# Moving the overflow-block bookkeeping, two weight splits and a few small operations of a two-block transformer kernel

### Which function is being tuned?

```python
# 1024 tokens, width 1024, 64 experts in 8 groups, 2 experts for each token
g_logits = (xf @ w_group);  g_sel = argmax(g_logits)
e_logits = (xf @ w_expert).reshape(n_tok, 8, 8)[tok, g_sel]
top_p, top_i = lax.top_k(softmax(e_logits), 2)
expert_id = g_sel[:, None] * 8 + top_i
counts = segment_sum(ones, flat_e, 64)         # tokens of each expert
hid = silu(xb @ w1[e]) * (xb @ w3[e]);  y = hid @ w2[e]   # for each expert
x = x + sum over both experts of gate * y
x = rmsnorm(x, final_norm)
# second block, its start
mod = silu(c) @ w_ada + b_ada                  # six sections: shifts, scales, gates
h = rmsnorm(x, norm_mix_w) * (1 + sc_m) + sh_m
z, xbc, dt_raw, q, k, v = split(h @ w_in)
dt = softplus(dt_raw + dt_bias);  A = -exp(a_log)
```

### What does the change do?

Four things move; no arithmetic is added or dropped, but for one copy kept in place of another.

1. In `back_and_logits`, the last VectorE sums for the modulation stand behind the last tile's `channels_out` and no longer ahead of it.
2. In `router`, the overflow bookkeeping goes out; only the counts are copied from PSUM. `experts` runs it on VectorE behind the first two gathers' index copies and clears, and SyncE waits for it before it stores the block list.
3. The mixer's first two ring halves are split by ScalarE and VectorE at the end of `experts`, and no longer at the start of `mixer_projections`.
4. The split of the small `w_dt` weights and the exponential of `a_log` stand later in `mixer_projections`.

```diff
@@ back_and_logits, vector
                 scale(t)
-                mod.add(dve, 2 * t + 1, 2 * t + 2)
+                if t < TT - 1:
+                    mod.add(dve, 2 * t + 1, 2 * t + 2)
                 if t + 3 < TT:
                     add(0, t + 3)
-            mod.add(dve, 2 * TT, mod.count)
             channels_out(TT - 1)
+            mod.add(dve, 2 * TT - 1, mod.count)
@@ router, vector
-            dve.tensor_copy(cnt[:, :], psc[:, :])
-            dve.memset(extra[:, :], 0.0)
-            dve.drain()
-            for j in range(1, T // SLOTS):
-                dve.scalar_tensor_tensor(extra[:, :], cnt[:, :], float(SLOTS * j), extra[:, :], ALU.is_gt, ALU.add)
-                dve.drain()
...
-            dve.tensor_copy(m.info_i[:, 0:1], per_part[:, 0:1])
-
+            dve.tensor_copy(m.counts[:, :], psc[:, :])
             dve.wait_ge(tabled, 1)
@@
+def overflow_blocks(dve, m, scratch, info_made):
+
+    extra, cum, le, per_part = scratch
+    dve.memset(extra[:, :], 0.0)
+    dve.drain()
+    for j in range(1, T // SLOTS):
+        dve.scalar_tensor_tensor(extra[:, :], m.counts[:, :], float(SLOTS * j), extra[:, :], ALU.is_gt, ALU.add)
+        dve.drain()
...
+    dve.tensor_copy(m.info_i[:, 0:1], per_part[:, 0:1])
+    dve.drain()
+    dve.sem_inc(info_made, 1)
@@ experts
         @block.sync
         def _(sp):
+            sp.wait_ge(info_made, 1)
             sp.dma_start(m.info_dram, m.info_i[:, :]).then_inc(info_stored, 16)
...
             over_pairs(act, step)
+            for i in range(2):
+                m.ring.make_high(act, 2 * MIXER + i)
...
                 dve.memset(B.xg[j][:, :], 0.0).then_inc(cleared, 1)
+            overflow_blocks(dve, m, overflow, info_made)
             dve.wait_ge(turned, 1)
...
             over_pairs(dve, step)
+            for i in range(2):
+                m.ring.make_low(dve, 2 * MIXER + i)
@@ mixer_projections, scalar
             act.sem_inc(ps_free, 6)
-            for i in range(2):
-                m.ring.make_high(act, 2 * FIRST + i)
-            act.wait_ge(small, 64)
-            act.activation(R(w_dt[0][:, :, :]), w_dt[1][:, :, :], ACT.Copy).then_inc(dt_high, 1)
-            act.activation(a_log[:, :], a_log[:, :], ACT.Exp).then_inc(a_exp, 1)
             act.wait_ge(eps_made, 1)
...
                     values_out(step - 6)
+                if step == TT:
+                    act.wait_ge(small, 64)
+                    act.activation(R(w_dt[0][:, :, :]), w_dt[1][:, :, :], ACT.Copy).then_inc(dt_high, 1)
+            act.activation(a_log[:, :], a_log[:, :], ACT.Exp).then_inc(a_exp, 1)
@@ mixer_projections, vector
-            for i in range(2):
-                m.ring.make_low(dve, 2 * FIRST + i)
-            dve.wait_ge(dt_high, 1)
-            dve.tensor_tensor(R(w_dt[1][:, :, :]), w_dt[1][:, :, :], rounded(w_dt[0][:, :, :]), ALU.subtract).then_inc(dt_split, 1)
...
                 if step >= 3:
                     low_part(step - 3)
 
+            dve.wait_ge(dt_high, 1)
+            dve.tensor_tensor(R(w_dt[1][:, :, :]), w_dt[1][:, :, :], rounded(w_dt[0][:, :, :]), ALU.subtract).then_inc(dt_split, 1)
```

More of the change, by code:

```diff
@@ L1217, in router @@
         empty = sb("empty", [P, PAIRS])
-        cnt, extra, cum = sb("counts", [P, EXPERTS]), sb("extra_blocks", [P, EXPERTS]), sb("extra_cum", [P, EXPERTS])
-        le, per_part = sb("passed", [P, EXPERTS]), sb("block_info", [P, 4])
         psp = ctx.enter_context(nc.psum_tensor("ps_rank", [P, TT, EXPERTS], F32))
@@ L1380, in code_tokens @@
     dve.drain()
+def overflow_blocks(dve, m, scratch, info_made):
[5 more added lines that the diff above has]
+        dve.drain()
+    dve.tensor_tensor_scan(cum[:, :], m.ones[:, 0:EXPERTS], extra[:, :], 0.0, ALU.mult, ALU.add)
+    dve.drain()
+    dve.tensor_scalar(le[:, :], cum[:, :], m.part_iota[:, 0:1], None, ALU.is_le)
+    dve.tensor_copy(m.n_extra[:, :], cum[0:1, EXPERTS - 1:EXPERTS])
+    dve.drain()
+    dve.reduce_sum(per_part[:, 0:1], le[:, :], axis=AX.X)
+    dve.tensor_tensor(extra[:, :], extra[:, :], le[:, :], ALU.mult)
+    dve.drain()
+    dve.reduce_sum(per_part[:, 1:2], extra[:, :], axis=AX.X)
+    dve.drain()
+    dve.tensor_tensor(per_part[:, 2:3], m.part_iota[:, 0:1], per_part[:, 1:2], ALU.subtract)
+    dve.drain()
+    dve.tensor_scalar(per_part[:, 3:4], per_part[:, 2:3], 1.0, float(SLOTS * EXPERTS), ALU.add, ALU.mult)
+    dve.drain()
+    dve.tensor_tensor(m.info_i[:, 1:2], per_part[:, 3:4], per_part[:, 0:1], ALU.add)
+    dve.tensor_copy(m.info_i[:, 0:1], per_part[:, 0:1])
+    dve.drain()
+    dve.sem_inc(info_made, 1)
 class ExpertBuffers:
@@ L1471, in scatter_tokens @@
                                    bounds_check=2 * T - 1, oob_is_err=False)
+MIXER = 7
 def experts(nc, m, a):
@@ L1485, in experts @@
         cleared, codes_scattered, info_stored = sem("gathered_cleared"), sem("codes_scattered"), sem("info_stored")
+        info_made = sem("info_made")
+        overflow = [ctx.enter_context(nc.sbuf_tensor(n, [P, w], F32))
+                    for n, w in (("extra_blocks", EXPERTS), ("extra_cum", EXPERTS), ("passed", EXPERTS), ("block_info", 4))]
         block = ctx.enter_context(nc.Block())
@@ L1715, in mixer_projections @@
     acts = (high, low)
-    FIRST = 7
+    FIRST = MIXER
     with ExitStack() as ctx:
@@ L2888, in program @@
             gla_output(nc, m, a)
-        with nc.cleanup_on_exit():
+        with nc.sbuf_tensor("counts", [P, EXPERTS], F32) as counts, nc.cleanup_on_exit():
+            m.counts = counts
             with nc.sbuf_tensor("logits", [P, TT, GROUPS + EXPERTS], F32) as m.logits:
```

### Where does the old version spend its time?

How to read it: one execution, slowest core, us unless ns; L and a number is a source line. 1 busy time by engine, 2 the same in 40 slices (tenths; PEclk the granted TensorE clock), 3 DMA queues, 4 the chain that set the end, 5 groups by cost and what they waited for, 6 DMA issues and landing times. The chain is left out here.

```text
span 2740.3 us, 30483 instructions
## 1 busy us (share of the span) xinstructions
PE 2292.6 (84%) x11009; PEld 1620.2 (59%) x11009; DVE 1173.5 (43%) x2165; ACT 753.6 (28%) x1216; POOL 119.5 (4%) x169
## 2 busy tenths in 40 slices
PE   5999965896777878739999778797999895899897
PEld 4688732673222323216888446576888684788685
DVE  4321077554111111144343665546666424566623
ACT  3221135210000000046221135512444211444311
POOL 0000000003111111100000000000000000000000
PEclk9999988996998999969999989998999998999998
DMA  4011301447999999943123200044233323222322
GB/s 147 30 46 46 107 16 62 169 144 289 418 418 414 411 413 405 405 142 140 46 84 127 97 30 11 1 161 152 93 92 92 108 92 123 77 92 92 107 92 85
DMA packets 157526, 416.26 MB, mean 152 GB/s; under 512 B 21505, under 2 KB 66792, under 8 KB 141056
## 3 DMA queue, kind: packets, MB, share of 16 engines
q1 hardware_dynamic: 139968, 371.04, 36.4%
q0 software_dynamic: 17472, 44.10, 4.7%
HBM read 389.61 MB, written 45.38 MB: 159 GB/s over the span
## 5 line engine op out<-in xcount | busy, mean ns | idle before, releaser
L2619 PE MATMUL ps_up<-big_rounded,weight_ring_rounded 128*128 128x512 f32 x2112 | 495.8, 397 | 19.1 <-DVE weight_ring_rounded L2503 19.1
L2619 PEld LDWEIGHTS ps_up<-big_rounded,weight_ring_rounded 128*128 128x128 f32 x2112 | 399.9, 189 | 114.6 <-issue 10.1
L1417 PE MATMUL ps_hid<-big,gatheredT 128*64 128x512 f32 x1024 | 258.0, 662 | 80.4 <-DMA big<-in_moe_w_dram 79.1
L2742 PE MATMUL ps_down<-weight_ring_rounded,hidden_rounded 128*128 128x512 f32 x1056 | 250.5, 400 | 24.1 <-DVE weight_ring_rounded L2503 24.1
L2503 DVE TENSOR_TENSOR weight_ring_rounded<-weight_ring,weight_ring_rounded 128x1024 fp32r<-128x1024 f32 x132 | 160.4, 1223 | 236.0 <-ACT weight_ring_rounded L2497 234.4
L2742 PEld LDWEIGHTS ps_down<-weight_ring_rounded,hidden_rounded 128*128 128x128 f32 x1056 | 202.4, 192 | 72.2 <-DVE weight_ring_rounded L2503 25.0
L1417 PEld LDWEIGHTS ps_hid<-big,gatheredT 128*64 128x64 f32 x1024 | 89.8, 152 | 247.8 <-issue 246.0
L2497 ACT ACTIVATE weight_ring_rounded<-weight_ring 128x1024 fp32r<-128x1024 f32 x132 | 138.3, 1056 | 234.8 <-DMA weight_ring<-in_w_down_dram 173.7
L360 PE MATMUL ps_mix_in<-big_rounded,weight_ring_rounded 128*128 128x512 f32 x768 | 179.5, 395 | 0.0
L360 PE MATMUL ps_gla_in<-weight_ring_rounded,big_rounded 128*128 128x512 f32 x768 | 178.6, 395 | 0.0
L315 DVE TENSOR_TENSOR weight_ring_rounded<-weight_ring,weight_ring_rounded 128x2048 fp32r<-128x2048 f32 x30 | 68.4, 2289 | 245.4 <-ACT weight_ring_rounded L310 245.3
(11 more groups left out here) (416 smaller groups left out, 2753.4 us busy)
## 6 DMA issues: line engine op xcount, KB each, us to landing
big<-in_moe_w_dram SPq DMA_DIRECT2D x192, 1024.0 KB, 20.4
weight_ring<-in_w_up_dram SPq DMA_DIRECT2D x176, 256.0 KB, 3.0
weight_ring<-in_w_down_dram SPq DMA_DIRECT2D x88, 256.0 KB, 2.8
ada_piece<-in_w_ada_dram POOLq DMA_DIRECT2D x32, 512.0 KB, 4.1
weight_ring<-in_gla_w_in_dram SPq DMA_DIRECT2D x12, 1024.0 KB, 5.0
weight_ring<-in_w_in_dram SPq DMA_DIRECT2D x12, 1024.0 KB, 6.6
big<-in_x_dram SPq DMA_DIRECT2D x16, 512.0 KB, 9.0
contribution_now<-contributions SPq DMA_DIRECT2D x16, 512.0 KB, 4.9
```

Of the source, the lines that this page charges most:

```text
L1417: last = pe.matmul(B.psU[rows_of_half(h), s, :].rearrange("p (w n) -> p w n", w=2), B.xT[s][:, k, rows_of_half(h)], m.w13[u][:, :, k, :], ...
L2619: last = pe.matmul(ps[:, 4 * s + n, :], R(weights[i][:, k, c * P:(c + 1) * P]), R(m.hT[j](2 * q + k)), start=(q == k == i == j == 0), stop ...
L2742: last = pe.matmul(ps[:, t, c, :], u[i][:, k, t * P:(t + 1) * P], R(weights[j][:, c, :]), start=(k == i == j == 0), stop=(k == FT - 1 and ...
```

### What were the times without the change?

| what | value |
|---|---|
| median of 3 runs (lowest, highest) | 2742.57 us (2741.37, 2744.07) |
| the profiled execution: its time, its span | 2742.95 us, 2740.3 us |
| PE, DVE, ACT, POOL busy | 84%, 43%, 28%, 4% of the span |
| overflow bookkeeping on DVE (L1341 to L1361) | 634.62 to 641.46 us |
| table matmuls on PE (L1251), last of them | 634.66 to 636.57 us |
| memory traffic, 615 to 644 us and 700 to 1150 us | 392 and 413 GB/s |
| first gather on POOL, PE's first turn of what it brought | 645.87 us, 652.70 us |
| gather, from issue to landing (32 of them) | 6.7, 8.2, 9.7 us (least, median, most) |
| `experts`: last work of ACT and of DVE, POOL sees the last scatter landed | 1181.79, 1181.94 and 1192.75 us |
| contributions, 16 loads of 512 KB, median to landing | 4.9 us |

### What was expected?

Three serial stretches were taken as the bound, the expert stage moving as a whole at 413 GB/s. Gains of 2.7 us up to the gather and 5.0 us in the mixer sum to 7.7: 2742.6 to 2734.9, predicted 2735.0, range 2731.5 to 2739.0 us.

### Faster or slower?

Run time stayed within half a per cent, down by 0.30%.

The changed kernel takes 2736.16 us, median of 20 runs, where the kernel before took 2744.44 us, median of 20. The ratio is 0.9970, with a 95% interval of 0.9963 to 0.9976: 8.2 us faster, between 6.6 and 10.2. The forecast was 2735.0 us and a gain of 7.7 us.

The account below looks back on a forecast made before the run.

Parts of the forecast that it names:

- three serial stretches: Logits' end, about 0.75 us gained; router's block, 2.6 us; mixer's first add, 5.5 us of which 5 kept.
- the two large terms: Mixer's earlier first add, 5.0 us kept of 5.5, and the router's block ending 2.6 us sooner.
- the two small terms: Logits gaining about 0.75 us, and the earlier first gather keeping about 2.7 of 3.3 us.
- the first add of the mixer: Mixer: add held by small weights until 1206.37 us would start near 1201.3 instead of 1206.80, 5.5 us sooner.
- What was kept of it: Mixer: 5 of 5.5 us kept, since the third tile's contributions now queue behind the small loads.
- The splits in their new place: End of experts: splits lie between 1182 and 1192.75, where ACT and DVE wait for the last scatter, costing nothing.
- The exponential fell into a wait: Mixer: the moved exponential falls in ACT's wait for weights; no separate gain was counted.
- The router: Router: 6.8 us of DVE bookkeeping is little on the path; block ends near 640.8 instead of 643.41, 2.6 us.
- The gather: First gather goes out 3.3 us earlier; more flight falls under the weight loads, so about 2.7 us stay.
- the step: First gather: more of its flight falls under the weight loads, so about 2.7 of 3.3 us stay.
- The logits' end: Logits: PE is busy with tile 6 until 610.19 and waited only 0.78 us for channels; about 0.75 us gained.

### Why was the prediction right, and where its sizes were off?

The kernel was forecast to become 7.7 us faster, 2735.0 us, by three serial stretches. It became 8.2 us faster (ratio 0.9970, 0.9963 to 0.9976; 2736.16 us). The direction and the mechanism of the two large terms held, and their sizes nearly; the two small terms were off.

**The main cause: the first add of the mixer no longer waits for small loads.** The kernel before issued the first contributions at 1196.03 us and began the first add at 1206.80, because ScalarE and VectorE first awaited four small loads (32 KB of weights and three vectors of 4 KB). These were issued behind 2.6 MB of other loads (five of 512 KB), and ScalarE could go on at 1206.37 us. In the changed kernel the add begins 4.98 us behind the issue, held by its own contributions alone. The forecast said 5.3 us. With only the first use of the small weights moved behind the token loop, the kernel took 2738.97 us against 2744.24 (0.9982, 0.9972 to 0.9992), about 4.9 of the 8.2 us (2.2 to 7.7). With only the 8 us of ring splits moved out of the stage, it took 2744.61 us (1.0004, 0.9994 to 1.0014): the engines waited longer for the same loads. With both, 2739.24 us against 2744.83 (0.9979, 0.9969 to 0.9988), and in the trace PE's first turn came 0.91 us earlier than with the small weights moved alone. So the splits' move can pay only once the other wait is gone, and its 0.9 us are seen at that turn alone: the times of the two kernels don't tell them apart.

The rows tell two parts of the small loads' lateness apart. The last of them, of 4 KB, was issued only at 1203.31 us, 7.28 us behind the first contributions, and 3.38 us of that SyncE's queue spent on the issue of one 4 KB load ahead of it (dt_bias). Then 3.06 us passed until ScalarE went on. No run issued the small loads first, so it isn't shown how much of this the large ones ahead of them made. The Trainium skill (DMA: Bandwidth & Descriptors, Anatomy of one DMA) gives a transfer issued by GpSimd a fixed cost of about 2.0 us that hardly depends on its size, and says that most of it is the confirmation of the last write. The 3.06 us of this load, issued by SyncE behind others, are 1.1 us more; no run here shows what they are made of.

**What was kept of it.** The forecast kept 5.0 of the mixer's 5.5 us, because the third tile's contributions would come late. The add moved by 5.79 us and PE's first turn by 4.87, with a wait of 1.14 us for the third tile's contributions between (0.22 before). So the forecast was right on where some of the gain would go. Its reason was that these contributions would queue behind the small loads. Their issue did not: it came at 1201.96 us, right behind the add that freed the buffer (1201.93). They then took 5.63 us until the add, 4.71 us before; why is not shown.

The large projections began 4.83 us earlier (93.61 us behind the issue, 98.44 before), and that is near the upper end of what the traces show. The three traces with both of the mixer's parts have 93.50, 93.61 and 95.95 us, the three with neither 98.44, 98.57 and 98.76 us: 2.5 to 5.3 us, 4.2 on the mean, of the 5.0 that were forecast. The forecast did not have what took the rest. In three of the four traces in which the small loads were no longer awaited, VectorE waited 1.9 to 2.3 us for the fourth tile's contributions. In the fourth, that of the changed kernel, it waited 0.54 us, and in the four others 0.6 to 1.0 us. The clock of the first 24 matmuls did the other part (below). The times put the mixer's two parts at 5.8 us (3.3 to 8.5).

**The splits in their new place cost nothing, as forecast.** VectorE ended them at 1186.39 us, and the block went on at 1191.01, when the last scatter had landed.

**The exponential fell into a wait, as forecast.** From the small projection to the first large one it took 13.17 us in both kernels (1281.30 to 1294.47 before, 1274.73 to 1287.90 after). The exponential itself ran at 1276.51 us, and ScalarE then still waited 5.14 us for weights. A load of ScalarE's tables took 1.28 us in both traces. The Trainium skill (ScalarE: Activation LUTs, What ACT_TABLE_LOAD costs) gives about 1283 ns for the load itself, which agrees, and some 1.4 us more for a drain. The traces don't show the drain: in the kernel before, the table load ahead of the exponential began at 1206.65 us, right behind the operation that ended at 1206.63, and the exponential began at 1207.94, 1.31 us behind that end. So by the measurement the change of tables cost 1.3 us here in all.

**The router: 2.6 us forecast, 2.84 measured, out of 6.8 us of work removed.** The reason given was PE, whose column sums of gate_ffn end soon behind the bookkeeping. VectorE now waits 1.95 us for the tables and 2.01 us for those sums. With the sums moved to the router's start, where PE is idle, the router took 23.42 us instead of 25.51, which shows the bound directly. With the bookkeeping moved and nothing else the kernel took 2741.92 us against 2744.24 (0.9991, 0.9981 to 1.0002), and the router 25.52 us where it had taken 28.35.

**The gather was forecast to lose 0.6 us of its head start to the weight loads, and lost none.** From the router's start to the first turn of gathered tokens it takes 34.12 us, 3.13 less than before, although the router gave only 2.84. So no such loss is seen for this change. From GpSimd's issue of the first gather to the turn the time was 6.83 us before and 6.52 us after. In the five traces with the old router it ran from 6.83 to 8.02 us, so the flight varies by more than the 0.6 us that was taken off. When the gather was sent 2.09 us earlier still, it took 7.81 us and only 0.80 us of the lead was left at the turn, which is the size of loss the step had in mind, but one trace can't tell it from that spread.

**The logits' end: 0.75 us forecast, 1.05 us in the trace with that part alone, 1.52 us in the trace of the changed kernel.** PE was indeed busy with the tile before, so the 2.7 us by which the channels come sooner were not gained. The forecast took only the wait of 0.78 us between two groups of 16 matmuls. The term was too small by 0.3 us, since one run of 32 also takes less than the two groups did: 6.94 us against 3.53 + 3.69, all at 1.2 GHz. The forecast also overlooked that the load of the bias becomes an end of its own: VectorE waited 0.88 us for it, and 0.23 us for PE. The rest is the clock: the same 32 matmuls took 4.55 us in the changed kernel's trace, and there VectorE waited 0.79 us for the bias load and not for PE. The times show no gain from this part alone (2743.52 us against 2744.24; 0.9999, 0.9989 to 1.0009).

**The sum.** In the trace the touched stretches lost 1.52 + 2.84 + 0.59 + 4.83 = 9.8 us, of which the 0.59 us of the expert stage's stretch lie within the spread of single traces; by the times the mixer's two parts, the moved bookkeeping and the moved modulation sums are worth 5.8 + 2.5 + 0.3 = 8.6 us one by one (2744.8 x 0.0021, 2744.2 x 0.0009, 2744.2 x 0.0001), and 8.2 together. Each of these small terms has an interval of some 2.7 us to either side, so it is in part luck that the forecast's 7.7 us and the measured 8.2 us agree so closely. The forecast of 2735.0 us was counted from a median of 2742.6 us of 3 runs; over 20 runs the kernel before stands at 2744.4 us, which is why the changed kernel is 1.2 us above the forecast with the larger gain.

### What carries over to other kernels?

- A block's first operation waits for the latest of several things. Work out each of their ends from the row of its issue or of its engine; moving one of them away is worth the distance to the next one, which is nothing while it isn't the latest. Here moving 8 us of split work gave nothing alone, and 0.9 us at PE's first turn once the small loads were out of the way.
- Small loads can land late when they are issued behind large ones. Here four of 4 to 32 KB, issued behind five of 512 KB, held their reader until 10.3 us behind the first issue. Such a reader should stand where they have long landed, not at the head of a stage. Issuing them first was not tried.
- When work is taken off one engine, look at what the other engines still do until the next barrier: 6.8 us removed from VectorE were 2.8 us of the block, and its next 2.1 us hung on eight columns' sums on PE.

### What did the runs show of the hardware that was not expected?

The clock of PE rises at a different point of the same code from trace to trace. The mixer's first 24 projection matmuls started at a granted clock of 0.50 (1.2 GHz) and ended at 1.00 (2.4 GHz) in all eight traces. But the rise came 2 to 3 us behind the first of them in the kernel before and the changed one, and over 5 us behind it in the kernel with the mixer's two parts alone, where they took 6.74, 6.99 and 8.37 us. Over the eight traces they took 6.53 to 8.37 us. PE had stood idle for over 30 us ahead of the stage's first turn in each. So up to 1.8 us can be lost or gained here that the change did not make. In the windows view of the kernel with both of the mixer's parts the row of 1226 to 1227 us has a granted clock of 0.50 and that of 1231 to 1232 us 0.90; in the changed kernel that of 1221 to 1222 us has 0.50, and that of 1222 to 1223 us 0.70.

The expert stage did not become shorter where PE was faster at its start. From the first turn of gathered tokens to the last scatter's landing it took between 539.4 and 541.6 us in all eight traces. The part of it up to the end of the first up ran from 11.7 to 13.3 us, by the clock again. The three traces with the shortest first part (11.74, 11.75 and 12.32 us) had the three longest stages (541.1, 541.4 and 541.6 us); the five others had first parts of 12.6 to 13.3 us and stages of 539.4 to 540.1 us. Why is not shown. The stage moves about 413 GB/s in each of the traces (411 to 413 from 700 to 1150 us). With the router shorter it started earlier and kept its length: from the end of the first up to the last scatter's landing it took 526.8 us with the bookkeeping moved alone, and 526.7 us in the kernel before.
